# A fused trunk layer on one core: the order of the mixer stage, and one wait of ScalarE

## The chip, the cores and the metric

The kernel runs on one core of a Trainium2 chip. The time is that of the device from start to end of one execution, in microseconds (us). Of the kernel before there are three runs, and their median is compared.

## The reference: what is computed

One trunk layer of a flow-matching backbone, float32, on 640 tokens of width 1024: 128 context tokens and 512 sample tokens, which share the weights. Per token group:

```
mod = silu(cond) @ ada_w + ada_b                    -> sh1, sc1, gt1, sh2, sc2, gt2   (6 x 1024)
h = rms_norm(x) * (1 + sc1) + sh1
z = h @ w_in                                        -> q k v o gates gu gv pz cb cc cx
y_a = sigmoid(o) * (mlstm forward + mlstm backward) (4 heads of 64, q k v and gates)
y_b = gu * (ws @ gv + b)                            (chunks of 128 tokens)
y_c = (windowed means of pz - pz) @ pool_w * scale
y_d = cb * conv3(cc * cx)
x = x + gt1 * rms_norm(concat(y) @ w_out)
h = rms_norm(x) * (1 + sc2) + sh2
x = x + gt2 * rms_norm((silu(gate) * val) @ ffn_down),   val, gate = conv3(h @ ffn_up)
```

The mLSTM runs over chunks in order, each with a state handed to the next, once forward and once backward. `ada_w` has 6144 columns. The final states of the context are outputs too.

## The kernel before, in words

All matmul operands are split into a high and a low part (WHI and WLO for weights, Hhi and Hlo for activations), and a product is three matmuls. Weights come in units of 512 KB (128 x 1024 floats) through a ring of four slots (`RING`, line 45): SyncE loads a unit into RAW, ScalarE (ACT) copies it to WHI, VectorE (DVE) subtracts to WLO. SyncE loads a unit as soon as the unit four earlier has been split, or, for units that TensorE (PE) reads unsplit from RAW (those of "ada"), has been read.

**The written-out order.** After the head of the kernel the mixer stage is a list of steps, `MIX_STEPS` (line 63). PE, ACT and DVE each walk the same list in order, and each does its own part of each step; between engines there are semaphores. `plan_units` (line 106) derives from the list the order of the weight units, `plan_pairs` (line 141) gives the steps their banks: of four pairs of PSUM banks two (0 and 1) go round in turn for the steps of the list other than B and C; PE may write a pair again when its reader has drained it (`wait_free`, line 403). `goal` (line 446) says how many units are split ahead of each step: up to three (`AHEAD`) past those the step uses. ACT and DVE do these splits first and then their part of the step.

**The steps around the change.**
- `cc cx cb pz o`, each with 0 or 1: one feature tile of `h @ w_in`, 48 matmuls on PE (line 1530). Then ACT copies cc and pz into tile SA; DVE multiplies cx into SA and makes the convolution (lines 1272 to 1283); DVE multiplies cb into Y; for pz DVE makes the window sums (`pool_tile`, line 1306). `pl` multiplies the pooled tile by pool_w on PE (line 1685) and ACT copies the result to Y; ACT's copy of pz 1 into SA waits for the matmuls of pl 0. ACT puts the sigmoid of `o` in TMP, and `output_gate` (DVE, line 1299) multiplies it with HA; the first such product is made at the end of C9.
- `ad n`, `rows n`: two of the 48 blocks of mod. PE multiplies (16 matmuls, line 1501), DVE copies four rows of the result to MODROW (line 1068), PE turns them into columns with four small matmuls (line 1511), DVE adds the bias (MODC, line 1054). There is one MODROW, so each rows step comes before the next copy.
- `ada p`, `p2 p`: a gate's 512 columns, from four raw units (16 matmuls, line 1486, about 7 us); DVE copies to MODROW, PE spreads the rows (line 1519), DVE makes GATE (lines 1081, 1086).
- `B n`, `C n`: unit n of the mLSTM, one of the ten pairs of chunk and direction in `MUNITS` (line 76). B: PE makes q times k (line 1643), DVE the mask, ACT the exponential, DVE the product (line 1230), which also frees the bank of B (line 1643 waits for it before B n+1). C: PE multiplies by the values and the carried state (lines 1662, 1667) and makes the state's update from the weighted keys KW (line 1678); DVE divides, adds to HA and updates the state (lines 1238 to 1259). GpSimd (POOL) makes KW of the next unit (line 720) after DVE has read the update of this one.

In the list before, two mLSTM steps and one pair ad/rows stand between two features: `("B", n+2), ("rows", k), ("ad", k+1), ("C", n+1)`, then a feature.

**After the list** comes the output projection (`PLAN_OUT`), whose first three activation chunks (ASHI, ASLO) are split ahead of step o 1. ASHI lies in memory over row buffers of the mLSTM, one of which (QW2) unit 9's matmuls read; therefore ACT waits there for the matmuls of all ten units: `act.wait_ge(psN_full, len(MUNITS))`.

Of the kernel before, what the change touches and what calls it, by code (L numbers as in the profile page):

```python
# [61 lines left out]
              ("rows", 3)]  # L62
MIX_STEPS = [
# [7 lines left out]

AD_BLOCKS = [range(4 * i, 4 * i + 4) for i in range(4)] + [range(24 + 2 * i, 26 + 2 * i) for i in range(8)]
PLAN = HEAD_STEPS + MIX_STEPS
# [2 lines left out]
MUNITS = [(0, 0), (0, 1), (1, 0), (4, 1), (2, 0), (3, 1), (3, 0), (2, 1), (4, 0), (1, 1)]  # L76
# [105 lines left out]
def hybrid_trunk_layer(nc, x_prompt, x_sample, state_C, state_n, state_m, c, c_ctx, norm_g, ada_w, ada_b, w_in,  # L182
# [22 lines left out]
    with ExitStack() as ctx:  # L205
# [16 lines left out]
        def sem(name):  # L222
            return ctx.enter_context(nc.semaphore(name))
# [133 lines left out]
        psN_full, psC_full = sem("psN_full"), sem("psC_full")  # L357
# [54 lines left out]
        def wait_copied(eng, key):  # L412
            eng.wait_ge(drained[USE[key][0]], USE[key][3])
# [33 lines left out]
        for at_, (stage, s) in enumerate(ALL):  # L447
            key = s if stage == "" else (stage,) + (s or ())
            if stage == "up":
                for n in range(2 * FT):  # L450
                    pair, f, _, _ = USE[("up", n % 4)]
                    release[UP0 + n] = (filled[pair], f + n // 4, at_)
                pos = UP0 + 2 * FT
                goal[at_] = pos
                continue
            end = UPTO[key]
            if s[0] in ("ada", "ad"):
                for q in range(pos, end - 1):
                    n_ada += 1
                    release[q] = (ada_used, n_ada, at_)  # L460
                release[end - 1] = (filled[USE[key][0]], USE[key][1], at_)
            elif s[0] == "k" and stage:
                n_chunk += 1
                release[pos] = (chunk_used, n_chunk, at_)
            elif s[0] == "k2":
                u = USE[(stage, "epi", PASS_TILES[s[1]][-1])]
                for q in range(2):
                    release[pos + q] = (filled[u[0]], u[1], at_)
            elif s in (("v", 2), ("gv", 1)):
                for q in (1, 2):  # L470
                    release[pos - q] = (filled[USE[key][0]], USE[key][1], at_)
            elif not stage and s[0] in FEATURE:
                release[pos] = (filled[USE[key][0]], USE[key][1], at_)
            pos = end
# [56 lines left out]
        def _(sp):  # L531
            def source(u):
                if u[0] == "ada":
                    _, p, q = u
                    return [(0, 2, 512, ada_v[:, 2 * q:2 * q + 2, 512 * p:512 * p + 512])]
                if u[0] == "ad":
                    b, n = AD_BLOCKS[u[1]][0], len(AD_BLOCKS[u[1]])
                    return [(0, KC // n, P * n, ada_v[:, KC // n * u[2]:KC // n * (u[2] + 1), P * b:P * (b + n)])]
                if u[0] == "up":

                    f = P * (u[1] // 2) + D_FF * (u[1] % 2)
                    return [(0, KC, P, up_v[:, :, f:f + P])]
                if u[0] == "ft":
                    return [(0, KC, P, win_v[:, :, u[1]:u[1] + P])]
                if u[0] == "vg":
                    q = u[1]
                    return [(0, 4, DG, win_v[:, 4 * q:4 * q + 4, V0:V0 + DG]),
                            (DG, 4, 16, win_v[:, 4 * q:4 * q + 4, G0:G0 + 16])]
                if u[0] == "gv":
                    return [(0, 4, DG, win_v[:, 4 * u[1]:4 * u[1] + 4, GV0:GV0 + DG])]  # L550
                return [(0, 1, D, (wout_v if u[0] == "out" else down_v)[:, u[1]:u[1] + 1, :])]
# [211 lines left out]
        def _(act):  # L763
# [17 lines left out]
            def split_to(n):  # L781

                while split[0] < n:
                    u = split[0]
                    split[0] += 1
                    if not is_split(u):
                        continue
                    act.wait_ge(raw_in[u % RING], raw_count(u))
                    wait_slot(act, u)
                    act.activation(WHI[:, u % RING, 0:width(u)], RAW[:, u % RING, 0:width(u)], ACT.Copy)\  # L790
                        .then_inc(hi_split, 1)
# [5 lines left out]
            def modulate(k):  # L797

                scaled_copy(Y[:, k, 0:CTX], Y[:, k, 0:CTX], 0, 0, k)
                scaled_copy(Y[:, k, CTX:TOK], Y[:, k, CTX:TOK], 0, 1, k).then_inc(h_act, 1)  # L800
# [99 lines left out]
            def chunks_to(n):  # L900

                while n_chunk_hi[0] < n:
                    m = n_chunk_hi[0]
                    src, w = chunk_source(m)
                    stage, half, k = CHUNKS[m]
                    if stage == "out" and half == 0:
                        y = OUT_ORDER[k]
                        if y < 2:
                            act.wait_ge(y_made, y + 1)
                        else:  # L910
                            wait_copied(act, ({1: "gu", 2: "pl", 3: "cb"}[y // 2], y % 2))
                    wait_chunk_slot(act, m)
                    act.activation(ASHI[:, m % 3, 0:w], src, ACT.Copy).then_inc(act_hi, 1)  # L913
                    n_chunk_hi[0] += 1

            for at_, s in enumerate(PLAN):
                if at_ == len(HEAD_STEPS):

                    act.wait_ge(mod1, 1)
                    for g in range(TILES - 2, TILES):  # L920
                        wait_copied(act, ("xt", g))
                    modulate(0)
                    for k in range(KC):
                        if k % 2:
                            act.wait_ge(h_dve, k // 2 + 1)
                        else:
                            act.wait_ge(h_act, k // 2 + 1)
                        act.activation(Hhi[:, k, :], Y[:, k, :], ACT.Copy).then_inc(h_hi, 1)
                        if k % 2 == 0 and k + 2 < KC:
                            modulate(k + 2)  # L930
                split_to(goal[at_])
                if s == ("o", 1):
                    act.wait_ge(psN_full, len(MUNITS))
                    chunks_to(3)
                mix(s)

# [885 lines left out]
```

## Time and profile before

| | |
|---|---|
| runs, us | 871.22, 873.92, 874.95; median 873.92 |
| profiled execution | 871.22 us, its span 869.5 us |
| PE busy | 821.0 us (94%) |
| DVE busy | 531.2 us (61%) |
| ACT busy | 350.8 us (40%) |
| POOL busy | 86.1 us (10%) |
| mean granted clock of PE | 0.976 of full |

The span runs from the first to the last instruction. PE is the engine with the most work; the chain of work that ended last lies on it for 83% of the span, on DVE for 7%, on DMA for 5%.

### The profile page before, as it was taken

What the parts mean: (1) busy time and instruction counts of PE and PEld (TensorE: products, weight loads), DVE (VectorE), ACT (ScalarE), POOL (GpSimd) and SP (SyncE); (2) the same over time, 40 slices, a digit from 0 to 9 for tenths busy, and PEclk for the clock granted to TensorE, in tenths of its full rate; (3) what the DMA queues carried; (4) which work ended last, traced back from release to release, by engine and by line L of the source; (5) the groups of instructions that cost most, each with busy time, mean ns of one, the idle gap of its engine ahead of it and who ended that gap; (6) DMA issues with size and microseconds to landing.
All of it is one profiled execution on the core that took longest, in us unless ns stands there. A gap on an engine that the chain in (4) does not pass through costs nothing.

```text
span 869.5 us, 13027 instructions
## 1 busy us (share of the span) xinstructions
PE 821.0 (94%) x4891; PEld 724.7 (83%) x4891; DVE 531.2 (61%) x763; ACT 350.8 (40%) x555; POOL 86.1 (10%) x118
## 2 busy tenths in 40 slices
PE   3679999999999979899999999999999999999996
PEld 2569999988976568659999999999999958888785
DVE  3873185797868557896555555555565564445854
ACT  3683252323111224783434343424333343335542
POOL 2630003121210026120000000000000000000000
PEclk8789999999999989999999999999999999999999
DMA  9872117578514684454222323132222063332662
GB/s 294 276 205 73 49 51 206 148 131 156 164 55 121 194 271 129 145 145 123 73 76 69 93 58 91 51 94 72 72 72 72 24 217 121 121 121 98 215 207 85
DMA packets 99951, 109.54 MB, mean 126 GB/s; under 512 B 7000, under 2 KB 79864, under 8 KB 99656
## 3 DMA queue, kind: packets, MB, share of 16 engines
q1 hardware_dynamic: 94103, 95.77, 36.7%
q0 software_dynamic: 3952, 11.53, 5.2%
q10 hardware_dynamic: 1856, 1.71, 0.6%
q8 instruction: 25, 0.41, 0.2%
q14 instruction: 15, 0.11, 0.0%
HBM read 106.19 MB, written 2.82 MB: 125 GB/s over the span
## 4 chain that ended last, share of the span: by engine, by line
PE 83%; DVE 7%; DMA 5%; issue 3%; ACT 3%; SPq 0%; ACTq 0%; DVEq 0%
PE PAIR L1530 47%; PE PAIR L1707 21%; PE PAIR L1540 3%; PE PAIR L1486 2%; DMA RAW<-in_ada_w_dram 2%; PE PAIR L1501 2%; DVE WLO L1030 2%; ACT WHI L790 1%; PE PAIR L1667 1%; PE PAIR L1643 1%; PE PAIR L1662 1%; DMA RAW<-in_w_out_dram 1%; PE PAIR L1678 1%; DVE T L1387 1%; DMA RAW<-in_w_in_dram 1%
## 5 line engine op out<-in xcount | busy, mean ns | idle before, releaser
L1530 PE MATMUL PAIR<-Hhi,WHI 128*128 128x320 f32 x960 | 224.7, 313 | 4.5 <-DVE Hlo L1370 3.5
L1530 PE MATMUL PAIR<-Hlo,WHI 128*128 128x320 f32 x960 | 222.5, 310 | 0.0
L1530 PE MATMUL PAIR<-Hhi,WLO 128*128 128x320 f32 x960 | 222.4, 310 | 0.0
L1030 DVE TENSOR_TENSOR WLO<-RAW,WHI 128x1024 fp32r<-128x1024 f32 (+1 forms) x115 | 146.4, 1284 | 61.9 <-ACT WHI L790 57.1
L1530 PEld LDWEIGHTS PAIR<-Hhi,WHI 128*128 128x128 f32 x960 | 161.9, 189 | 6.6 <-issue 6.3
L1530 PEld LDWEIGHTS PAIR<-Hlo,WHI 128*128 128x128 f32 x960 | 162.6, 189 | 0.0
L1530 PEld LDWEIGHTS PAIR<-Hhi,WLO 128*128 128x128 f32 x960 | 162.2, 189 | 0.0
L790 ACT ACTIVATE WHI<-RAW 128x1024 fp32r<-128x1024 f32 (+1 forms) x115 | 119.1, 1049 | 41.7 <-DMA RAW<-in_ada_w_dram 14.4
L1707 PE MATMUL PAIR<-WHI,ASHI 128*128 128x512 f32 x300 | 95.9, 401 | 9.7 <-DVE GATE L1081 5.1
L1707 PE MATMUL PAIR<-WLO,ASHI 128*128 128x512 f32 x300 | 95.3, 399 | 0.0
L1707 PE MATMUL PAIR<-WHI,ASLO 128*128 128x512 f32 x300 | 95.2, 399 | 0.0
L989 ACT ACTIVATE UP<-PAIR 128x128 f32<-128x128 f32 x132 | 36.5, 350 | 139.6 <-PE PAIR L1530 139.6
L1452 DVE SCALAR_TENSOR_TENSOR CV<-UP,FW,CV 128x642 f32<-128x642 f32 x88 | 78.1, 888 | 12.9 <-DVE CV L1448 1.7
L1707 PEld LDWEIGHTS PAIR<-WHI,ASHI 128*128 128x128 f32 x300 | 56.8, 191 | 26.0 <-issue 11.0
L1448 DVE TENSOR_SCALAR CV<-UP,FW 128x642 f32<-128x642 f32 x44 | 24.4, 556 | 88.1 <-ACT UP L989 87.0
L1707 PEld LDWEIGHTS PAIR<-WHI,ASLO 128*128 128x128 f32 x300 | 57.2, 191 | 13.5
L1707 PEld LDWEIGHTS PAIR<-WLO,ASHI 128*128 128x128 f32 x300 | 57.1, 190 | 13.7
L1440 DVE TENSOR_TENSOR WLO<-RAW,WHI 128x1024 fp32r<-128x1024 f32 x44 | 53.8, 1222 | 14.8 <-ACT WHI L983 14.4
L913 ACT ACTIVATE ASHI<-ACTF 128x386 fp32r<-128x386 f32 (+1 forms) x44 | 20.4, 470 | 80.6 <-PE PAIR L1707 80.6
L1355 DVE TENSOR_TENSOR ASLO<-ACTF,ASHI 128x386 fp32r<-128x386 f32 (+1 forms) x44 | 21.4, 492 | 45.3 <-ACT ASHI L913 45.3
L1501 PE MATMUL PAIR<-WHI,CONDHL 128*128 128x256 f32 (+1 forms) x96 | 33.3, 373 | 16.7 <-DVE WLO L1030 12.7
L983 ACT ACTIVATE WHI<-RAW 128x1024 fp32r<-128x1024 f32 x44 | 46.7, 1062 | 0.1
(218 smaller groups left out, 835.8 us busy)
## 6 DMA issues: line engine op xcount, KB each, us to landing
RAW<-in_ada_w_dram SPq DMA_DIRECT2D x48, 512.0 KB, 4.5
RAW<-in_ffn_up_dram SPq DMA_DIRECT2D x44, 512.0 KB, 3.7
RAW<-in_ffn_down_dram SPq DMA_DIRECT2D x44, 512.0 KB, 3.3
RAW<-in_w_in_dram SPq DMA_DIRECT2D x20, 512.0 KB, 4.8
RAW<-in_w_out_dram SPq DMA_DIRECT2D x16, 512.0 KB, 5.2
WE<-weight_rows POOLq DMA_DIRECT2D x20, 128.0 KB, 4.8
out_dram<-X SPq DMA_DIRECT2D x5, 512.0 KB, 5.6
X<-in_x_sample_dram POOLq DMA_DIRECT2D x4, 512.0 KB, 6.0
```

The costliest lines, as they stand in the source:

```text
L790: act.activation(WHI[:, u % RING, 0:width(u)], RAW[:, u % RING, 0:width(u)], ACT.Copy)\
L983: act.activation(WHI[:, u % RING, 0:D], RAW[:, u % RING, 0:D], ACT.Copy).then_inc(hi_split, 1)
L989: last = act.activation(UP[:, q, r, o:o + b - a], PAIR[pair][:, a:b], ACT.Copy)
L1030: dve.tensor_tensor(WLO[:, u % RING, 0:w], RAW[:, u % RING, 0:w], WHI[:, u % RING, 0:w].bitcast(F32), ALU.subtract).then_inc(lo_split, 1)
L1355: dve.tensor_tensor(ASLO[:, m % 3, 0:w], src, ASHI[:, m % 3, 0:w].bitcast(F32), ALU.subtract)\
L1440: dve.tensor_tensor(WLO[:, u % RING, 0:D], RAW[:, u % RING, 0:D], WHI[:, u % RING, 0:D].bitcast(F32), ALU.subtract).then_inc(lo_split, 1)
L1448: dve.tensor_scalar(CV[:, q, r, :], UP[:, q, r, 0:AW], FW[:, 0, bass.ds(f, 1)], None, ALU.mult)\
L1452: dve.scalar_tensor_tensor(out=CV[:, q, r, :], in0=UP[:, q, r, k:k + AW], scalar=FW[:, k, bass.ds(f, 1)], in1=CV[:, q, r, :], op0=ALU.mult ...
L1501: last = pe.matmul(t[:, 0:w], CONDHL[:, c:c + P], part[:, u % RING, w * k:w * k + w], start=(q == 0 and k == 0 and part is WHI), stop=(q = ...
L1530: last = pe.matmul(t[:, 512 * half:512 * half + HALF], w[:, n_or_slot, cols(k)], h[:, k, HALF * half:HALF * half + HALF], start=(k == 0 an ...
L1540: last = pe.matmul(out, h[:, k, cols(g)], wt[:, slot, w * (k % 4):w * (k % 4) + w], start=(k == 0 and n == 0), stop=(k == KC - 1 and n == 2))
L1707: last = pe.matmul(t[:, c0:c0 + 512], a[:, m % 3, o:o + P], w[:, u % RING, c0:c0 + 512], start=(k == 0 and n == 0), stop=(k == last_k and ...
```

## The change

In `MIX_STEPS` the steps behind `("ad", 4)` stand in another order: the same steps, each once. Every C comes right after the B of the next unit and the ad step, and the rows step right after C; ada 5 comes ahead of o 0. One wait of ACT ahead of the split of the first three chunks is taken out.

```diff
--- before.py
+++ after.py
@@ -62,12 +62,12 @@
               ("rows", 3)]
 MIX_STEPS = [
     ("q", 0), ("q", 1), ("k", 0), ("k", 1), ("v", 0), ("v", 1), ("v", 2), ("kt", 0), ("kt", 1), ("gi", 0), ("gf", 0),
-    ("gv", 0), ("gv", 1), ("mx", 0), ("mx", 1), ("gu", 0), ("ct", 0), ("gu", 1), ("B", 0), ("ad", 4), ("cc", 0),
-    ("B", 1), ("rows", 4), ("ad", 5), ("C", 0), ("cx", 0), ("B", 2), ("rows", 5), ("ad", 6), ("C", 1), ("cb", 0),
-    ("B", 3), ("rows", 6), ("ad", 7), ("C", 2), ("cc", 1), ("B", 4), ("rows", 7), ("ad", 8), ("C", 3), ("cx", 1),
-    ("B", 5), ("rows", 8), ("ad", 9), ("C", 4), ("cb", 1), ("B", 6), ("rows", 9), ("ad", 10), ("C", 5), ("pz", 0),
-    ("B", 7), ("rows", 10), ("ad", 11), ("C", 6), ("pl", 0), ("pz", 1), ("B", 8), ("rows", 11), ("ada", 4), ("C", 7),
-    ("B", 9), ("pl", 1), ("C", 8), ("o", 0), ("p2", 4), ("ada", 5), ("C", 9), ("o", 1), ("p2", 5)]
+    ("gv", 0), ("gv", 1), ("mx", 0), ("mx", 1), ("gu", 0), ("ct", 0), ("gu", 1), ("B", 0), ("ad", 4), ("B", 1),
+    ("rows", 4), ("cc", 0), ("C", 0), ("B", 2), ("ad", 5), ("C", 1), ("rows", 5), ("cx", 0),
+    ("B", 3), ("ad", 6), ("C", 2), ("rows", 6), ("cb", 0), ("B", 4), ("ad", 7), ("C", 3), ("rows", 7), ("cc", 1),
+    ("B", 5), ("ad", 8), ("C", 4), ("rows", 8), ("cx", 1), ("B", 6), ("ad", 9), ("C", 5), ("rows", 9), ("cb", 1),
+    ("B", 7), ("ad", 10), ("C", 6), ("rows", 10), ("pz", 0), ("B", 8), ("ad", 11), ("C", 7), ("rows", 11), ("pz", 1),
+    ("B", 9), ("pl", 0), ("ada", 4), ("C", 8), ("pl", 1), ("p2", 4), ("ada", 5), ("C", 9), ("o", 0), ("p2", 5), ("o", 1)]
 
 AD_BLOCKS = [range(4 * i, 4 * i + 4) for i in range(4)] + [range(24 + 2 * i, 26 + 2 * i) for i in range(8)]
 PLAN = HEAD_STEPS + MIX_STEPS
@@ -930,7 +930,6 @@
                             modulate(k + 2)
                 split_to(goal[at_])
                 if s == ("o", 1):
-                    act.wait_ge(psN_full, len(MUNITS))
                     chunks_to(3)
                 mix(s)
```

## Rows read from the trace of the kernel before

**Rows 1.** Waits of PE, 100 to 400 us: waiter, releaser, total us, times, longest.

```profile
PE PAIR L1707 <- DVE GATE L1081: 5.1, 1, 5.1
PE PAIR L1707 <- DVE ASLO L1355: 3.3, 1, 3.3
...
PE PAIR L1501 <- DVE Y L1291: 0.6, 1, 0.6
...
PE PAIR L1685 <- DVE MODC L1054: 0.3, 1, 0.3
```

**Rows 2.** Windows: stretch; busy PE, PEld, DVE, ACT, POOL; PEclk; DMA share, GB/s.

```profile
309.00:312.00 3.00, 2.97 (x7) 2.43 (x8) 2.43 (x3) 0.00 (x0) 3.00 (x7) 0.50 0.94 306
360.00:366.00 6.00, 3.43 (x18) 2.87 (x19) 5.96 (x7) 1.91 (x5) 2.14 (x1) 1.00 0.19 50
384.00:400.00 16.00, 15.33 (x94) 15.36 (x95) 11.68 (x17) 9.12 (x14) 1.10 (x2) 0.89 0.58 167
```

**Rows 3.** Timeline of PE: start, us, line, operation, shape, count [idle before <-releaser].

```profile
309.03 1.19 PE L1707 MATMUL PAIR<-WHI,ASHI 128*128 128x512 f32 x2 [5.08 <-DVE GATE L1081]
...
313.70 0.63 PE L1707 MATMUL PAIR<-WHI,ASHI 128*128 128x512 f32 x2
...
316.49 0.62 PE L1707 MATMUL PAIR<-WHI,ASHI 128*128 128x512 f32 x2
```

**Rows 4.** Timeline of DVE, end of the mixer stage.

```profile
296.87 2.59 DVE L1030 TENSOR_TENSOR WLO<-RAW,WHI 128x1024 fp32r<-128x1024 f32 x2 [4.22 <-ACT WHI L790]
...
307.60 1.28 DVE L1081 TENSOR_TENSOR GATE<-PAIR,BG 128x512 f32<-128x512 f32 x2
```

**Rows 5.** Timeline of PE, 143 to 157 us.

```profile
143.31 0.38 PE L1501 MATMUL PAIR<-WHI,CONDHL 128*128 128x256 f32 x1
...
145.31 0.45 PE L1530 MATMUL PAIR<-Hhi,WHI 128*128 128x320 f32 x2
...
152.44 1.48 PE L1643 MATMUL PAIR<-QK 64*128 64x128 f32 x8
...
153.85 0.60 PE L1511 MATMUL PAIR<-SELHL,MODROW 4*128 4x2 f32 x4
...
154.38 0.39 PE L1501 MATMUL PAIR<-WHI,CONDHL 128*128 128x256 f32 x1
...
156.47 0.44 PE L1667 MATMUL PAIR<-XE,V 128*64 128x128 f32 x4
```

**Rows 6.** Timeline of DVE, 146 to 163 us.

```profile
146.12 0.69 DVE L1230 TENSOR_TENSOR XE<-XE,PAIR 128x512 f32<-128x512 f32 x1 [0.76 <-issue]
...
149.29 0.41 DVE L1068 COPY MODROW<-PAIR 4x256 f32<-4x256 f32 x1
...
162.46 0.15 DVE L1257 COPY NS<-PAIR 64x1 f32<-64x1 f32 x1
```

**Rows 7.** Timeline of POOL, the keys of the second unit.

```profile
164.40 0.63 POOL L720 TENSOR_TENSOR KW<-KT,COLS 128x256 f32<-128x256 f32 x1
```

**Rows 8.** Timeline of PE, the period from B5 to B6.

```profile
209.84 1.48 PE L1643 MATMUL PAIR<-QK 64*128 64x128 f32 x8
...
213.76 0.38 PE L1662 MATMUL PAIR<-QW,CST 128*128 128x128 f32 x2
...
217.72 0.54 PE L1530 MATMUL PAIR<-Hhi,WHI 128*128 128x320 f32 x2
...
224.93 0.48 PE L1643 MATMUL PAIR<-QK 64*128 64x128 f32 x2
```

**Rows 9.** Timeline of DVE, row copies in the cx, cb and pz periods.

```profile
218.34 0.41 DVE L1068 COPY MODROW<-PAIR 4x256 f32<-4x256 f32 x1
...
230.97 0.40 DVE L1068 COPY MODROW<-PAIR 4x256 f32<-4x256 f32 x1
...
248.20 0.40 DVE L1068 COPY MODROW<-PAIR 4x256 f32<-4x256 f32 x1
```

**Rows 10.** Timeline of ACT, copies of pz 1 into the pooled tile.

```profile
256.81 0.83 ACT L883 ACTIVATE SA<-PAIR 128x128 f32<-128x128 f32 x3 [6.08 <-PE PAIR L1530]
```

## The prediction

> **What bounds the kernel now.** I read the page first: TensorE (PE) is busy for 821.0 of 869.5 us, so time can only be won or lost where PE waits, where its clock falls, or in the tail. The waits by releaser come next [rows 1]. Between 142 and 309 us, the whole stretch in which the changed order runs, PE waits three times: 0.6, 0.3 and 5.1 us. The last of these stands at its end, in front of the first matmul of the output projection. Then the clock by windows [rows 2]: it is full throughout the mixer stage (the page's slices agree), and half (0.50, the 1.2 GHz level) just after the 5.1 us wait. The matmuls show its price [rows 3]: six pairs take 4.67 us from 309.03 to 313.70 and 2.79 us from 313.70 to 316.49, so 1.9 us are lost.
>
> So the order in use can yield at most 5.1 + 0.9 + 1.9 = 7.9 us. Where the 5.1 us come from stands on VectorE (DVE) [rows 4]: before it may copy the rows of ada 5 it must make two splits of weights, for which it idles 4.2 us behind ScalarE's half of the split, whose data come late because ada 5's raw units held the ring. After the copy come unit 9's division, the first output gate and at 307.60 the copy of p2 5 that PE's pair of banks waits for.
>
> **The change, part by part.** Every matmul, copy and load stays. New is the order: each C(n) runs one input feature earlier, right behind "B(n+1), ad", and each rows step comes right behind C, where it used to stand one feature (7.2 us) later. In the weight ring only o 0 and the four units of ada 5 swap places. All engines run the list in order, so I walk PE down the new list with the old durations and ask at each step whether its input is there. Durations [rows 5]: B 1.4 (152.44 to 153.85), ad 2.0, a feature 7.13 (145.31 to 152.44), rows 0.53.
>
> *B1.* It now follows ad 4 at 145.31 with no feature between, and needs unit 0's product on DVE (it frees the bank). That product runs 146.12 to 146.81 [rows 6], so PE starts at 146.9: wait 1.6. Behind it on PE stand rows 4 and everything else.
>
> *rows 4.* It needs ad 4's row copy, which DVE makes after two splits, at 149.29 to 149.70 [rows 6]. PE is free at 148.3 and starts at 149.8 (an answer takes about 0.14): wait 1.5. Then cc 0 runs to 157.5 and C0 starts.
>
> *C1.* It now comes only 5.5 us after C0 starts (C0 1.9, B2 1.4, ad 5 2.1), at 163.0; before, C0 started at 156.47 [rows 5] and C1 a feature later. Its state half needs GpSimd's weighted keys, which wait until DVE has read C0's state. In the old trace DVE ends that at 162.61 [rows 6] and the keys are ready at 165.03 [rows 7], 8.6 us after C0's start and 2.4 after DVE's end. DVE will be about 0.5 us less late this time, so: 157.5 + 8.6 - 0.5 = 165.6. PE has used 1.0 on the other half: wait 1.6, bounds 1.3 to 2.1.
>
> *rows 5.* DVE ends C0 at 163.1, then needs 5.5 us for unit 2's mask, query product and product, two splits and the row copy (6.4 for the same and a short multiplication in the cb 1 period, 224.93 [rows 8] to 231.37 [rows 9]). That is 168.6, with PE free at 166.7: wait 2.0, bounds 1.5 to 2.6.
>
> *The regular periods.* One period is feature, B, ad, C, rows. T is the start of B, the end of the feature. The old distances [rows 8] from B5 at 209.84: C ends at +7.88 with rows inside, so at +7.35 without; the next B is at +15.09. The new rows step needs the row copy by +7.35. Old ends of the copy [rows 9]: after cx 1 at 218.75, T +8.91; after cb 1 at 231.37, T +6.44; after pz 0 at 248.60, with T at 240.02, +8.58. DVE's work ahead of the copy hangs on the feature itself (the convolution for cx, the pooling sums for pz), so it moves with T. Waits: cx 0 and cx 1 8.91 + 0.14 - 7.35 = 1.7 each; pz 0 8.58 + 0.14 - 7.35 = 1.4; cb and cc none. Bounds: 1.3 to 2.0 for each cx, 1.0 to 1.8 for pz 0. DVE still has 1 to 2 us free in each period.
>
> *pz 1.* pl 0 now comes after pz 1, and ScalarE may overwrite the pooled tile only when pl 0 is done; ada 4 needs the same pair of banks. The copies take 0.83 us [rows 10] and start after pl 0's matmuls: wait 1.1 on PE (bounds 0.8 to 1.5). DVE's pooling sums start 2.7 us later than before, but pl 1 now stands 11 us behind pl 0, which covers that.
>
> *The end.* From T of pz 1: ada 4 ends at +10.7, C8 +13.7, pl 1 +14.9, p2 4 +16.8, ada 5 +23.8, C9 +26.9, o 0 +34.1, p2 5 +36.0, o 1 +43.2. DVE's splits for out 6 again wait for data freed by ada 5: about +31.5. Row copy +32, C9 +36, gate +37, p2 5's copy +38. All of that lies under o 0 and o 1, so the 5.1 us wait goes. What is late next is ScalarE's sigmoid of o 1, which frees the pair of banks of the first output tile: 0.9 us. If the splits came 5 us later still, nothing would change.
>
> *The removed wait.* ScalarE waited for C9 before it overwrote the old row buffers. It now reaches that place after the sigmoid of o 0, and o 0's matmuls come after C9 on PE. Worth 0.
>
> Sum of waits: 1.6 + 1.5 + 1.6 + 2.0 + 3.4 + 1.4 + 1.1 + 0.9 = 13.5 new, against 5.1 + 0.9 = 6.0 gone: +7.5 us.
>
> **The clock.** The half clock behind the 5.1 us wait goes: -1.9. New risk: from 145.3 to 150.3 PE runs only B1 and rows 4 (1.9 us of small matmuls), and from 163.9 to 169.2 only 1.5 us. The rows disagree on what such a gap does: a wait of 3.3 us at 359 [rows 1] left the clock full between 360 and 366 [rows 2], a shorter one at 384 (PE busy 15.33 of 16) was followed by a loss (0.89 between 384 and 400) [rows 2]. Each gap costs between 0 and 1.9; these two are nearest to the 5.1 us one, so I take 1.9 for each. The single waits of 1.1 to 1.7 between full-size matmuls I take at 0. Clock in all: +1.9. The Trainium skill (TensorE: Matmul & The Clock Gate, HAM oscillation) says that a kernel whose PE stops briefly between groups of matmuls is throttled anew at each gap and pays each time; by that all six places would cost, which is a rival below. This trace agrees in part only, as those two rows show.
>
> **After 309 us** the order is as before. The reload of X2 starts with the second output gate, now after the projection's first matmul instead of before it; its sums were waited for by nobody. 0, bounds 0 to +2.
>
> Total: +7.5 + 1.9 = +9.4. The profiled execution took 871.22 us (span 869.5), the lowest of the three shown and 2.7 under their median; so 880.6 by it, 883.3 by the median. I put 882.
>
> **Rivals.**
> *A. The gaps leave the clock full.* For it: the 3.3 us wait. Against: the one at 384. +7.5 - 1.9 = +5.6: 877 to 879.5. I count it as the low side of the forecast.
> *B. Each gap costs clock.* Six gaps (two at the start, cx 0, cx 1, pz 0, pz 1) of 1.9: +7.5 - 1.9 + 11.3 = +16.9, 888 to 891. Against: 0.6 and 0.3 us waits cost none.
> *C, the other side: the row copies come in time.* If DVE made the copy of each ad before C ends, as in the cb period (+6.4), only B1, keys, pz 1 and the end remain: 1.6 + 1.6 + 1.1 + 0.9 = 5.2, and against 6.0 + 1.9 it gives -2.7: 868.5 to 871. It decides from a row copy earlier than T + 7.2. Against: in cx and pz periods the copy hangs on the feature's end by 8.6 to 8.9 us of DVE work in program order.
> *D. The end wait stays*, because the loads behind ada 5 are later still than 5 us: +5.1 + 1.9 on the forecast, 889. Against: 5 us of cover.
> *E. The order does nothing*, PE's waits only change place: within 1 us of 874.
>
> **Numbers.** Forecast with A 0.66, B 0.08, D 0.04, C 0.12, E 0.10. A measurement here can tell about 0.5% (4.4 us) from no change. Slower: 0.62 of the first, B and D, some of E: 0.76. Same: the lowest end of the forecast, most of E, half of C: 0.16. Faster: the rest of C: 0.08. Range 873 to 890.
>
> **What would show it.** In the changed kernel's waits of PE: matmuls of B (releaser DVE product) 1.6; the rows matmuls waiting for MODROW five times, 1.5 to 2.0; the state matmuls for KW 1.6; ada 4 for ScalarE's copy 1.1; the first projection matmul under 1 us, for ScalarE's sigmoid, with full clock behind it. Clock of 0.5 near 150 and 169 would bear out the two losses. Wrong if the rows matmuls never wait, or if a wait of over 3 us stands at the end of the stage.

## The result and the profile after

The changed kernel takes 886.83 us (median of four runs, 886.43 to 888.51) against 872.85 us for the kernel before (four runs): a ratio of 1.0171, 95% interval 1.0143 to 1.0198. It is 14 us slower, where +9.4 was worked out and 882 written down. The profiled executions, 886.34 and 871.22 us, have spans of 884.6 and 869.5 us, 15.1 apart.

The page of the changed kernel: its span, the busy time of each engine, and PE's clock in tenths over 40 slices:

```profile
span 884.6 us, 13033 instructions
...
PE 827.9 (94%) x4891; PEld 730.3 (83%) x4891; DVE 526.2 (59%) x763; ACT 350.6 (40%) x555; POOL 86.4 (10%) x118
...
PEclk8879998899999999999999999999999999999998
```

PE's busy time went up by 6.9 us though it does the same work, so part of the loss is work done slower. From the first matmul of B0 to the first of the output projection the stage takes 182.9 us (142.19 to 325.05), before 167.1 (141.91 to 309.03): 15.7 us more. Behind it the rest takes 0.9 us less (559.6 against 560.5).

The waits of PE in that stage, by releaser, as [rows 1]:

```profile
PE PAIR L1510 <- DVE MODROW L1067: 7.9, 6, 1.9
PE PAIR L1642 <- DVE XE L1229: 1.4, 1, 1.4
PE PAIR L1677 <- POOL KW L720: 1.3, 1, 1.3
PE PAIR L1485 <- ACT SA L883: 1.0, 1, 1.0
PE PAIR L1706 <- ACT TMP L895: 0.9, 1, 0.9
```

These are 12.5 us in ten waits, against 6.0 us in three. The timeline of PE has each of them (start, us, line, operation, shape, count, and in brackets the idle time before it with its releaser); ahead of 147.13 stands ad 4, ahead of 150.02 B1:

```profile
147.13 1.48 PE L1642 MATMUL PAIR<-QK 64*128 64x128 f32 x8 [1.38 <-DVE XE L1229]
...
150.02 1.01 PE L1510 MATMUL PAIR<-SELHL,MODROW 4*128 4x2 f32 x4 [1.41 <-DVE MODROW L1067]
...
168.48 0.49 PE L1677 MATMUL PAIR<-V,KW 128*128 128x128 f32 x2 [1.29 <-POOL KW L720]
...
171.56 0.60 PE L1510 MATMUL PAIR<-SELHL,MODROW 4*128 4x2 f32 x4 [1.93 <-DVE MODROW L1067]
...
189.83 0.67 PE L1510 MATMUL PAIR<-SELHL,MODROW 4*128 4x2 f32 x4 [1.36 <-DVE MODROW L1067]
...
207.61 0.60 PE L1510 MATMUL PAIR<-SELHL,MODROW 4*128 4x2 f32 x4 [0.90 <-DVE MODROW L1067]
...
239.64 0.60 PE L1510 MATMUL PAIR<-SELHL,MODROW 4*128 4x2 f32 x4 [1.36 <-DVE MODROW L1067]
...
272.80 0.60 PE L1510 MATMUL PAIR<-SELHL,MODROW 4*128 4x2 f32 x4 [0.96 <-DVE MODROW L1067]
...
284.31 1.02 PE L1485 MATMUL PAIR<-RAW,COND 128*4 128x512 f32 x2 [1.00 <-ACT SA L883]
...
325.05 0.70 PE L1706 MATMUL PAIR<-WHI,ASHI 128*128 128x512 f32 x2 [0.89 <-ACT TMP L895]
```

In order: B1, rows 4, the update of C1, rows 5, rows 6, rows 7, rows 9, rows 11, ada 4, the first projection matmul. A wait costs the start of the next instruction up to 0.1 us more than its idle time, since the next matmul would have begun under the end of the last.

The windows of six features (stretch, its us, busy us of PE, PEld, DVE, ACT, POOL, then PE's clock, DMA share, GB/s), behind rows 4, 5, 6, 7, 9 and 11:

```profile
150.95:160.49 9.54, 9.54 (x49) 9.35 (x48) 2.05 (x4) 1.58 (x2) 0.00 (x0) 0.73 0.45 131
172.10:180.87 8.77, 8.77 (x50) 8.58 (x49) 5.28 (x14) 0.00 (x0) 1.82 (x3) 0.81 0.58 170
190.43:199.10 8.67, 8.67 (x50) 8.48 (x49) 5.00 (x9) 0.25 (x1) 1.82 (x3) 0.81 0.80 80
208.14:215.37 7.23, 7.23 (x50) 7.04 (x49) 7.05 (x14) 0.00 (x0) 1.87 (x3) 1.00 0.60 138
240.17:248.93 8.76, 8.76 (x50) 8.57 (x49) 5.08 (x9) 0.00 (x0) 1.82 (x3) 0.81 0.80 210
273.33:280.56 7.23, 7.23 (x49) 7.04 (x48) 4.61 (x11) 0.00 (x0) 0.00 (x0) 1.00 0.01 3
```

The same 48 matmuls take 7.23 us at full clock and 8.7 to 9.5 us where the clock is half for a part of them (mean 0.73 to 0.81). Four are slow: 2.3 + 1.5 + 1.4 + 1.5 = 6.8 us; with rows 4, 1.01 us instead of 0.60, the clock costs 7.2 us in this stage.

At the end of the stage DVE's work, which held PE before [rows 4], now lies under o 0 and o 1:

```profile
310.66 2.51 DVE L1029 TENSOR_TENSOR WLO<-RAW,WHI 128x1024 fp32r<-128x1024 f32 x2 [5.02 <-ACT WHI L790]
313.08 0.67 DVE L1067 COPY MODROW<-PAIR 4x512 f32<-4x512 f32 x1
...
319.16 1.28 DVE L1080 TENSOR_TENSOR GATE<-PAIR,BG 128x512 f32<-128x512 f32 x2
```

The two splits behind the late loads, ada 5's row copy at 313.08 and the copy of p2 5 at 319.16 are all done before PE comes to the projection at 325.05. The second output gate at 324.94 waits for the same sigmoid as PE.

The account of the stage: waits 12.5 - 6.0 = +6.5, clock +7.2, together 13.7 of 15.7. Of the remaining 2.0 some 0.6 are the overlaps lost at the seven additional waits, and 1.3 a small step: a rows step behind C starts 1.09 us after C's last group began (221.82 to 222.91), a feature there started 0.91 us after (216.81 to 217.72), and there are seven of these.

### The profile page after: what moved, and what is told of

It reads as the page before. It is cut to its first block, busy times and chain, and to the rows that moved or that the text cites. A ratio compares the mean times of both kernels' runs of the same rounds, so it can differ in the third digit from the quotient of the medians.

```text
span 884.6 us, 13033 instructions
## 1 busy us (share of the span) xinstructions
PE 827.9 (94%) x4891; PEld 730.3 (83%) x4891; DVE 526.2 (59%) x763; ACT 350.6 (40%) x555; POOL 86.4 (10%) x118
## 4 chain that ended last, share of the span: by engine, by line
PE 71%; DVE 6%; DMA 2%; issue 2%; ACT 2%; ACTq 0%; DVEq 0%; SPq 0%
PE PAIR L1529 43%; PE PAIR L1706 21%; PE PAIR L1485 3%; DMA RAW<-in_ada_w_dram 2%; DVE WLO L1029 1%; ACT WHI L790 1%; PE PAIR L1666 1%; DVE T L1386 1%; PE PAIR L1661 1%; PE PAIR L1518 1%; PE PAIR L1510 1%; DVE ASLO L1354 0%; PE PAIR L1500 0%; PE PAIR L1642 0%; DVE X L1394 0%
## 5 line engine op out<-in xcount | busy, mean ns | idle before, releaser
L1529 PE MATMUL PAIR<-Hhi,WHI 128*128 128x320 f32 x960 | 227.3, 316 | 4.5 <-DVE Hlo L1369 3.5
L1529 PE MATMUL PAIR<-Hhi,WLO 128*128 128x320 f32 x960 | 225.1, 313 | 0.0
L1529 PE MATMUL PAIR<-Hlo,WHI 128*128 128x320 f32 x960 | 225.0, 313 | 0.0
L1029 DVE TENSOR_TENSOR WLO<-RAW,WHI 128x1024 fp32r<-128x1024 f32 (+1 forms) x115 | 141.6, 1241 | 66.4 <-ACT WHI L790 62.3
L1529 PEld LDWEIGHTS PAIR<-Hhi,WHI 128*128 128x128 f32 x960 | 164.6, 192 | 6.9 <-issue 6.4
L1529 PEld LDWEIGHTS PAIR<-Hlo,WHI 128*128 128x128 f32 x960 | 164.9, 192 | 0.0
L1529 PEld LDWEIGHTS PAIR<-Hhi,WLO 128*128 128x128 f32 x960 | 164.5, 192 | 0.0
L1706 PEld LDWEIGHTS PAIR<-WHI,ASLO 128*128 128x128 f32 x300 | 56.9, 190 | 13.4
```

What stands on the lines that cost most here:

```text
L1029: dve.tensor_tensor(WLO[:, u % RING, 0:w], RAW[:, u % RING, 0:w], WHI[:, u % RING, 0:w].bitcast(F32), ALU.subtract).then_inc(lo_split, 1)
L1529: last = pe.matmul(t[:, 512 * half:512 * half + HALF], w[:, n_or_slot, cols(k)], h[:, k, HALF * half:HALF * half + HALF], start=(k == 0 an ...
L1706: last = pe.matmul(t[:, c0:c0 + 512], a[:, m % 3, o:o + P], w[:, u % RING, c0:c0 + 512], start=(k == 0 and n == 0), stop=(k == last_k and ...
```

## The experiments

Every time is given beside the kernel before on the same chip. "Stage" is the stretch from B0 to the first projection matmul, "rest" what follows it, both in the one profiled execution of each kernel.

| kernel | median us | ratio to before (95%) | stage us | rest us |
|---|---|---|---|---|
| before | | | 167.1 | 560.5 |
| changed | 886.8 | 1.0171 (1.0143 to 1.0198) | 182.9 | 559.6 |
| rows late | 877.2 | 1.0030 (1.0012 to 1.0049) | 172.1 | 561.4 |
| copy first | 875.6 | 1.0021 (1.0002 to 1.0041) | 169.8 | 559.4 |
| filling | 880.9 | 1.0075 (1.0046 to 1.0104) | 176.6 | 558.7 |
| wait back | 887.5 | 1.0140 (1.0105 to 1.0174) | 182.9 | 561.0 |
| old start | 881.3 | 1.0127 (1.0088 to 1.0166) | 176.0 | 560.9 |
| rows early alone | 890.6 | 1.0196 (1.0172 to 1.0220) | 187.7 | 560.3 |
| end alone | 868.2 | 0.9953 (0.9937 to 0.9969) | 162.9 | 561.4 |
| end, copy first | 869.8 | 0.9964 (0.9949 to 0.9980) | 164.2 | 561.0 |
| states late | 885.8 | 1.0129 (1.0060 to 1.0198) | 180.0 | 560.7 |
| end, filling | 866.3 | 0.9924 (0.9902 to 0.9946) | 163.0 | 558.2 |

**Rows steps put back, C left early.**

```diff
-("C", 1), ("rows", 5), ("cx", 0), ("B", 3), ("ad", 6), ("C", 2), ("rows", 6), ("cb", 0), ("B", 4), ("ad", 7), ...
+("C", 1), ("cx", 0), ("B", 3), ("rows", 5), ("ad", 6), ("C", 2), ("cb", 0), ("B", 4), ("rows", 6), ("ad", 7), ...
```

> The changed kernel with the rows steps 5 to 10 put back to one feature later, behind the next B; C stays early, the start (B1, rows 4) and rows 11 stay as changed. Theory 1 (the place of the rows steps is the loss: PE waits there for DVE's row copy and its clock falls behind the wait): the waits of rows 5, 6, 7 and 9 (2.05 + 1.43 + 0.98 + 1.43 = 5.9 us of delay) and the slow features behind rows 5, 6 and 9 (1.55 + 1.5 + 1.55 = 4.6) go, about -10.5 us against the changed kernel: 876. Rival (C one feature early is the loss, because DVE and POOL then have the mLSTM chain on the path): the time stays within 3 us of 887 and PE waits in C or B instead.

Stage 172.1 us, 10.8 less than in the changed kernel; 877.24 us. Among its waits of PE (those of B1, of ada 4 and for the sigmoid stay as they were):

```profile
PE PAIR L1510 <- DVE MODROW L1067: 1.9, 2, 1.4
PE PAIR L1677 <- POOL KW L720: 1.3, 1, 1.3
```

Of the rows waits those of rows 4 and 11 are left, the two that were not moved back. C one feature early brought no wait in C beyond that of C1, so the rival falls: the place of the rows steps is the greater part of the loss.

**DVE's row copy ahead of the splits.**

```diff
+                copy_first = s[0] == "ad" and s[1] >= 4
+                if copy_first:
+                    mix(s)
                 split_to(goal[at_])
 ...
-                mix(s)
+                if not copy_first:
+                    mix(s)
```

> The changed kernel; DVE makes the row copy of ad 4 to ad 11 ahead of that step's two splits of weights instead of behind them. Theory 1 (the rows wait comes from the two splits, 2.4 us, ahead of the copy in DVE's queue): all rows waits go (8.3 us of delay, rows 11 only in part since it has no splits ahead, so some 7.3) and the half clock behind them (7 us) nearly all: about 873 to 875. Rival (the copy is late because of the mLSTM work and the convolution, not the splits): waits of 1 us or more stay at rows 6 and 9, time above 880.

875.64 us, the stage 169.8 (-13.0), with the order of the changed kernel untouched. What PE still waits for:

```profile
PE PAIR L1646 <- DVE XE L1229: 1.4, 1, 1.4
PE PAIR L1681 <- POOL KW L720: 1.3, 1, 1.3
PE PAIR L1489 <- ACT SA L883: 1.0, 1, 1.0
PE PAIR L1514 <- DVE MODROW L1067: 1.0, 1, 1.0
PE PAIR L1710 <- ACT TMP L895: 0.9, 1, 0.9
```

Only rows 11 (1.0, line 1514) waits for MODROW, which has no splits ahead of it. So the rows waits come from 2.4 us of splits that stood in DVE's queue ahead of a copy of 0.4 us. In the changed kernel this is to be seen behind cx 0:

```profile
187.09 2.36 DVE L1029 TENSOR_TENSOR WLO<-RAW,WHI 128x1024 fp32r<-128x1024 f32 x2 [0.26 <-ACT WHI L790]
189.37 0.40 DVE L1067 COPY MODROW<-PAIR 4x256 f32<-4x256 f32 x1
```

PE was ready for rows 6 at 188.4 and got the copy's end at 189.8. With the copy first the wait of B1 is left, and cc 0 behind it still takes 8.77 us, 1.5 of them lost to half clock.

**The waits filled with matmuls.**

```diff
+            def fill(t, n):
+                for k in range(n):
+                    pe.matmul(t[:, 512:512 + HALF], Hhi[:, k % KC, 0:P], Hhi[:, k % KC, 0:HALF], start=True, stop=True)
             def columns(s):
-                wait_copied(pe, ("ad", s[1]))
                 t = wait_free(pe, s)
+                fill(t, {4: 9, 5: 13, 6: 9, 7: 6, 9: 9, 11: 6}.get(s[1], 0))
+                wait_copied(pe, ("ad", s[1]))
```

and 9 and 8 of them ahead of the waits of B1 and C1, 69 in all (the text below counts 66).

> The changed kernel with matmuls of no use (128 x 320, into the unused half of the rows step's banks) in front of the waits of B1, C1 and rows 4, 5, 6, 7, 9 and 11: 66 of them, 0.147 us each, a little less work than each wait is long. No wait gets shorter by it. Theory 1 (four features run slow since PE's clock halves behind the waits): clock 1.00 from 142 us to the end of the stage, features of 7.2 us, the delays at the waits as before within 0.3 us each, and the time 6 to 8 us under the changed kernel: 879 to 881. Rival (the features are slow for another reason, or the matmuls cost time of their own): 886 to 890.

880.86 us. The window over the whole stage, and the timeline of PE at rows 4 (the filling is line 1507):

```profile
142.50:323.00 180.50, 176.73 (x1146) 143.33 (x1145) 130.06 (x253) 41.70 (x59) 21.06 (x34) 1.00 0.48 132
```

```profile
150.13 1.58 PE L1507 MATMUL PAIR<-Hhi 128*128 128x320 f32 x9
151.64 0.60 PE L1515 MATMUL PAIR<-SELHL,MODROW 4*128 4x2 f32 x4
```

The clock is 1.00 from 142.5 to 323 us. Rows 4 starts 6.46 us after ad 4 does (145.18 to 151.64), without the filling 6.43 (143.59 to 150.02), and is back at 0.60 us. The stage is 6.3 us shorter with 69 matmuls more and no wait resolved earlier. That is the clock: the 7.2 us of slow work are gone. Of them 1.0 was lost again at rows 7, whose DVE copy came later in this execution (3.06 us from the update of C3 to rows 7, in the changed kernel 2.07); the other filled waits end within 0.03 us of where they did. The Trainium skill (TensorE: Matmul & The Clock Gate, HAM oscillation) describes this cost in a kernel whose PE waits between groups of matmuls and is throttled again at every wait. Here PE was throttled behind the waits of rows 4, 5, 6 and 9 and not behind those of rows 7, rows 11 and ada 4, so the runs agree in part.

**The same wait, another place of the half clock.** The kernel with ScalarE's wait put back:

```diff
                 if s == ("o", 1):
+                    act.wait_ge(psN_full, len(MUNITS))
                     chunks_to(3)
```

> The changed kernel with ScalarE's wait for the matmuls of all ten mLSTM units put back ahead of the split of the first three chunks. Theory 1: it is satisfied when ScalarE comes there, so 887 within 1 us. Rival (taking it out let the split start earlier and was worth something): 1 us or more above 887.

887.52 us, its interval overlapping that of the changed kernel, and a stage of 182.9. ScalarE begins the split of the first chunks (its ASHI on line 913) 174.4 us after B0 with the wait and without it (143.72 to 318.16; 142.19 to 316.61): the removed wait was worth nothing, as predicted. As a second look at the same stage it shows more. Windows of its features behind rows 6 and rows 7:

```profile
191.64:198.88 7.24, 7.24 (x50) 7.05 (x49) 5.07 (x9) 0.32 (x1) 1.82 (x3) 1.00 0.92 78
208.15:216.92 8.77, 8.77 (x50) 8.58 (x49) 7.17 (x14) 0.29 (x1) 1.88 (x3) 0.81 0.66 180
```

In the changed kernel the feature behind rows 6 was the slow one and that behind rows 7 was not; here it is the reverse, with waits of 1.35 and 1.14 us against 1.36 and 0.90. So a wait of this size makes the clock fall in some executions and places and not in others; the sum over the stage came out alike.

**The start alone put back.**

```diff
-("B", 0), ("ad", 4), ("B", 1), ("rows", 4), ("cc", 0), ("C", 0), ("B", 2), ...
+("B", 0), ("ad", 4), ("cc", 0), ("B", 1), ("rows", 4), ("C", 0), ("B", 2), ...
```

> The changed kernel with cc 0 put back in front of B1 and rows 4 (B0, ad 4, cc 0, B1, rows 4, C0, B2, ad 5, C1, rows 5, then as changed). Theory 1 (at the start PE comes to B1 and rows 4 before DVE has their inputs, and its clock halves behind): the delays at B1 and rows 4 (1.54 + 1.48 us) and the slow feature cc 0 (2.4 us, and 0.4 in rows 4) go, the waits of C1 and rows 5 and all later ones stay: 5 to 6 us under 887, so 881 to 882. Rival (the waits only move on to the next place): 885 or more, with a longer wait at C1 or rows 5.

881.27 us, stage 176.0 (-6.9). The waits of B1 and rows 4 are gone and none took their place; that of the update of C1 (1.3) and those of rows 5, 6, 9 and 11 stay. The waits and the half clock of the start account for 5.7 us. The rest of the 6.9 is a sum of other differences between the two executions: the wait of rows 7 (1.0) did not come, the half clock behind rows 9 (1.5) neither, and that behind rows 5 cost 2.9 us instead of 1.5. One of the four times is 890.11, so the median carries little; the stage is clear.

**Rows early alone.** The kernel before with only this:

```diff
-("C", 0), ("cx", 0), ("B", 2), ("rows", 5), ("ad", 6), ("C", 1), ("cb", 0), ("B", 3), ("rows", 6), ("ad", 7), ...
+("C", 0), ("rows", 5), ("cx", 0), ("B", 2), ("ad", 6), ("C", 1), ("rows", 6), ("cb", 0), ("B", 3), ("ad", 7), ...
```

> The kernel before with one edit: rows 5 to 11 stand right behind C0 to C6, one feature earlier than before. Nothing else of the change is in it (the C steps, the start and the end stay). Theory 1: the rows wait is the loss by itself, also without C one feature early. By the distances of the trace of before: rows 6 about 3.5 us (its C is a short one), rows 7 0.6, rows 9 1.7, rows 11 1.3, together 7 us, less the 0.9 us of short waits of before, and 3 to 4.5 us of half clock behind rows 6 and 9: 882 to 884. Rival (the rows wait needs C one feature early, since only then is DVE late): within 2 us of 873.

890.6 us: the sign right, the size missed, 17.6 us over before instead of 9 to 11. The waits of PE in its stage:

```profile
PE PAIR L1511 <- DVE MODROW L1068: 8.2, 4, 3.3
PE PAIR L1707 <- DVE GATE L1081: 5.9, 1, 5.9
PE PAIR L1530 <- DVE MODC L1054: 3.3, 1, 3.3
```

The rows waits are 8.2 us: 3.3 at rows 6, as worked out, 1.4 at rows 9, 1.0 at rows 11, and 2.6 at rows 8, where a split waited for a late load. That of rows 7, 0.6 by the working, did not come. Two more waits had not been seen. The feature pz 1 waits 3.3 us (line 1530): it takes the pair of banks that rows 11 used, and DVE adds that step's bias only after the whole of C6. And the wait at the end of the stage is still there (5.9), as it must be with the end of before. Half clock comes on top: the features behind rows 6 and rows 9 take 8.8 us, the one behind rows 8 takes 10.0. Moving one step in a list that also deals out banks moves the banks of all steps behind it.

**The end alone.** The kernel before with the end of the changed list:

```diff
-("C", 8), ("o", 0), ("p2", 4), ("ada", 5), ("C", 9), ("o", 1), ("p2", 5)]
+("C", 8), ("p2", 4), ("ada", 5), ("C", 9), ("o", 0), ("p2", 5), ("o", 1)]
```

> The kernel before with the end of the changed list alone: behind C8 come p2 4, ada 5, C9, o 0, p2 5, o 1. Theory 1 (the end of the change is a gain on its own): the 5.1 us wait ahead of the output projection gives way to one of 0.9 us for the sigmoid of o 1, and the half clock behind it (1.9 us) goes: 6 us under before, 867 to 868. Rival (the 5.1 us wait comes from the loads behind ada 5, which are as late as before): 872 or more, with a wait of over 3 us at the first projection matmul.

868.23 us against 872.98, and a stage of 162.9, 4.2 us less, as expected for the waits (5.1 gone, 0.9 new). But the rest takes 0.9 us more, where the 1.9 us of half clock should have been won. The waits of PE from 142 to 400 us give the place of the greater part:

```profile
PE PAIR L1707 <- DVE ASLO L1355: 3.6, 1, 3.6
...
PE PAIR L1707 <- ACT TMP L895: 0.9, 1, 0.9
```

The wait for ASLO in the second pass of the projection, 3.3 us in the kernel before [rows 1] with full clock behind it [rows 2], is 3.6 us here and in the changed kernel, and now the clock is half behind it. In the changed kernel:

```profile
377.81 1.05 PE L1706 MATMUL PAIR<-WHI,ASHI 128*128 128x512 f32 x2 [3.57 <-DVE ASLO L1354]
378.66 1.05 PE L1706 MATMUL PAIR<-WHI,ASLO 128*128 128x512 f32 x2
...
381.76 0.63 PE L1706 MATMUL PAIR<-WLO,ASHI 128*128 128x512 f32 x2
```

Behind the wait of 3.57 us the pairs follow at 0.85 us (377.81 to 378.66) where 0.46 is usual. The twelve matmuls up to the next step take 4.58 us, in the kernel before 3.03. Most of the half clock was not removed, it moved to the next long wait. A new wait of 0.5 us stands between the two, for XN ahead of the first transposes; the changed kernel has it as well:

```profile
367.58 1.06 PE L1734 MATMUL PAIR<-IDENT,XN 128*128 128x128 f32 x8 [0.51 <-DVE XN L1408]
```

**The end alone, and DVE's copy first.** The same edit of DVE as above, on the kernel with the end alone.

> The kernel before with the end of the changed list and with DVE's row copy of ad 4 to ad 11 ahead of the two splits. Theory 1: in the order of before no rows step waits (they stand a feature later), so the earlier copy adds nothing: as the kernel with the end alone, 867 to 868, within 1 us. Rival (splits made later starve PE of weights): 1 to 4 us above it, with waits of features for WLO.

869.8 us, ratio 0.9964: 1.6 us above the end alone, where less than 1 was expected, though the two intervals overlap. In the order of before no rows step waits, so there is nothing for the earlier copy to win, and no new wait for WLO is there either. The stage is 1.3 us longer (164.2) since o 1 takes 1.5 us more, at half clock. Ahead of it PE did not wait at all, it made the four matmuls of p2 5:

```profile
295.47 1.98 PE L1523 MATMUL PAIR<-MODROW,SELHL 4*128 4x512 f32 x4
...
298.32 0.73 PE L1534 MATMUL PAIR<-Hhi,WLO 128*128 128x320 f32 x2
```

With the rows late o 1 lost the same 1.5 us at this place; with the end alone and in the changed kernel it did not. Why it came in two executions and not in the others stays open.

**The small outputs sent later.**

```diff
-                elif kind == "C" and n == 2:
+                elif kind == "C" and n == 6:
```

> The changed kernel; ScalarE sends the eight small outputs of the context's final states at step C6 instead of C2. In the changed kernel the wait of rows 7 (0.9 us), which the prediction did not have, has DVE's second split late behind a load of ada_w that landed late while those outputs were under way. Theory 1 (the small outputs slow the loads beside them): the wait of rows 7 goes, loads issued between 185 and 205 us land in under 7 us instead of up to 17, and loads behind C6 become slow instead, where rows 11 has no splits ahead and rows 10 comes before; time 1 us down to 1 us up of 887. Rival (the load was late for another reason, for instance since SyncE issued it late): the wait of rows 7 stays at 0.9 us.

The wait of rows 7 was not in the prediction. In the chain of work of the changed kernel it goes back to one load (start, us, what):

```profile
188.39 16.50 DMA RAW<-in_ada_w_dram
...
204.91 1.06 ACT WHI L790
```

It took 16.5 us to land, of a kind whose median is 4.4. Loads issued between 180 and 206 us, changed kernel, and then this one:

```profile
DMA to landing us min/median/max: 6.2/14.9/17.2
```

```profile
DMA to landing us min/median/max: 3.6/6.0/6.7
```

The largest time to landing falls from 17.2 to 6.7 us, and the wait of rows 7 is gone. The slow loads went where the outputs went. ScalarE now sends them from 249.4 to 252.9 us, and these are the loads issued between 240 and 275 us, first in the changed kernel, then in this one:

```profile
DMA to landing us min/median/max: 3.6/4.9/5.7
```

```profile
DMA to landing us min/median/max: 4.5/10.2/12.8
```

The two issued right then, at 251.7 and 252.9, took 10.9 and 12.8 us. So the eight outputs of the context's states, at most 64 KB each, slowed the weight loads beside them, and the rival falls. The kernel before had slow loads too (up to 18.0 us between 180 and 206), but the slowest, issued at 186.7 and landed at 204.7, was of the unit of cx 1, which PE began at 217.72. The median of two times is 885.8 us, and not to be told from 887. The stage is 2.9 us shorter, 1.0 of it the wait of rows 7; 1.4 more is half clock that did not come behind rows 6 in this execution.

**The end alone, with its later wait filled.**

```diff
+                if (stage, half, k, b) == ("out", 1, 5, 0):
+                    fill = wait_free(pe, ("out", "tr", 2))
+                    for q in range(26):
+                        pe.matmul(fill[:, 0:256], Hhi[:, q % KC, 512:640], Hhi[:, q % KC, 384:640], start=True, stop=True)
                 if b == 0:
                     wait_split(pe, u)
```

> The kernel before with the end of the changed list alone, and 26 matmuls of no use (128 x 256, about 0.12 us each, 3.1 us) on PE in front of the sixth chunk of the output projection's second pass, where that kernel waits 3.6 us for ASLO and then runs twelve matmuls in 4.57 us, which take 3.03 at full clock. Theory 1 (the end alone gave 4.2 us in the mixer stage and lost 0.9 us behind it because the clock now halves after this wait): the wait is as long with the filling, the clock stays full behind it, the twelve matmuls take 3.0 us, and the time is 1.5 us under the kernel with the end alone: 866.5 to 867, or 6 us under before. Rival (the 0.9 us were lost elsewhere): 868 or more, with the rest behind the mixer stage still above 561 us.

866.29 us against 873.59, ratio 0.9924. The timeline of PE around the filling (26 matmuls on line 1701) and the twelve behind it:

```profile
354.74 3.27 PE L1701 MATMUL PAIR<-Hhi 128*128 128x256 f32 x26
358.55 0.70 PE L1711 MATMUL PAIR<-WHI,ASHI 128*128 128x512 f32 x2 [0.54 <-DVE ASLO L1355]
```

The wait ends where it did, 52.8 us after the first projection matmul (52.7 with the end alone), and the twelve matmuls take 3.03 us again. The projection stage takes 74.9 us from its first matmul to the first of the next stage (with the end alone 76.4), as expected. A further 1.5 us of the shorter rest lie at the start of the up-projection, where this execution happened to keep the full clock; that is not the filling's doing, and the intervals of the two kernels overlap. Against before both are faster, by under 1%.

## Why the prediction was right or wrong

**The waits, place by place.** Delays of 13.5 us were summed. The idle times of the ten waits, 12.5 us, and the lost overlaps, about 0.1 each, come to 13.4:

| place | predicted | idle measured |
|---|---|---|
| B1 | 1.6 | 1.38 |
| rows 4 | 1.5 | 1.41 |
| update of C1 | 1.6 | 1.29 |
| rows 5 | 2.0 | 1.93 |
| cx 0, cx 1 (rows 6, rows 9) | 1.7 each | 1.36, 1.36 |
| cb 0 (rows 7) | 0 | 0.90 |
| pz 0 (rows 11) | 1.4 | 0.96 |
| pz 1 (ada 4) | 1.1 | 1.00 |
| sigmoid of o 1 | 0.9 | 0.89 |

Nine of the ten came out within 0.5 us. The method, distances from the feature's end in the old trace [rows 8, 9] laid over the new order, held because DVE's work ahead of the copy moves with the feature. The waits of rows 6, 9 and 11 came out 0.3 to 0.4 us short, about half of it since C takes 0.18 us longer when rows follow it: the distance of +7.35 should have been +7.53. That is no gain; it is the small step of the account, 1.3 us, which the prediction did not have.

**rows 7: a step of the prediction that failed.** "cb and cc none" took the copy at T +6.44 from the cb 1 period [rows 9] for cb 0 as well. Behind cb 0 the copy ended at 207.56, T (199.10) +8.5, as its second split waited for the load of 16.5 us. It cost 0.98 us of delay, nearly made up for by the smaller cx and pz waits.

**The end: right.** The 5.1 us wait went, the sigmoid of o 1 took its place with 0.89 us, and the first projection matmuls run at full clock. The experiment with the end alone shows it as a gain of its own, 4.2 us in the stage.

**The clock: mis-sized, and the greater part of the miss.** The step took "1.9 for each" of the two gaps at the start and put "the single waits of 1.1 to 1.7 between full-size matmuls" at 0. Measured in the stage: 2.7 us at the first gap (cc 0 and rows 4), 1.5 at the second, and 1.5 each behind two single waits of 1.36 us: 7.2 instead of 3.8. With the waits filled all of it went. Rival B, that each of the six gaps costs 1.9, 11.3 in all, overstated it as far: behind rows 11 and ada 4 the clock stayed full. That the sum came out between the two is no merit of the step, which had no means to tell which waits would cost clock; with the wait put back the places were others.

**The half clock behind the 5.1 us wait: it went and came back.** -1.9 was counted. It went at its place, but only 1.1 us were won up to the first transposes, as PE now waits 0.5 us for XN ahead of them. From there to the next transposes 1.9 us were lost: 1.55 of half clock behind the wait for ASLO, and a wait 0.3 us longer. Another 1.7 us were won at the down-projection, where the kernel before has half clock behind p2 11 and the changed one has not. The step spoke of none of these, and the last is luck: with ScalarE's wait put back the rest took 561.0 us instead of 559.6. The sum behind the stage, -0.9, is not a test of the step.

**The total.** For the waits +7.5 was worked out and +7.1 came; the small step added 1.3; the clock in the stage came to +7.2 instead of +3.8, the rest to -0.9 instead of -1.9; and the stage began 0.3 us later. That is 15.0 of the 15.1 in the spans; the medians differ by 14.0, against +9.4. The direction holds and so does the range of 873 to 890; the predicted 882 is 5 us low, for the clock above all.

## What to carry to other kernels

When a written-out order is changed, write down for each step when its input was ready relative to the event that the input hangs on, and lay these distances over the new order: nine of ten waits came out within 0.5 us that way, the tenth had a slow load behind it. Look at what stands in the supplier's queue ahead of the small thing that the busiest engine waits for: here 0.4 us of copy behind 2.4 us of splits cost 13 us, and turning the two round gave them back without touching the order. And measure the parts of a reordering by themselves: its end alone was 4.7 us faster, its rows steps alone 17.6 us slower.

## What the runs showed of the hardware

- The same wait of PE, 1.35 to 1.37 us between full-size matmuls, was followed by half clock (1.2 GHz) in some executions and not in others. Behind rows 6 it was so in the changed kernel and with the old start, not with the wait put back nor with the states late; behind rows 9 in all of these but with the old start. A wait of 3.3 us before the sixth chunk was followed by full clock in the kernel before, with the filling and with rows early alone, one of 3.57 to 3.60 us there by half in the eight other kernels that left it unfilled. A fall cost 1.4 to 1.6 us behind a single wait of 1.4 us, 1.5 to 2.9 where two waits lay close together, 3.0 behind the wait of 2.6 us with rows early alone. Matmuls of no use, laid into the waits, kept the clock full through the stage.
- The clock also fell where PE had not waited: behind the four matmuls of p2 5, 1.9 us in all, the feature o 1 took 1.5 us longer in two of the ten kernels that have this order there and not in the other eight.
- Eight outputs of at most 64 KB, sent together, made weight loads of 512 KB beside them take up to 17.2 us to land instead of 6.7. Sent 64 us later, they left those loads alone and made later ones take up to 12.8 us instead of 5.7.
